# The squares behind the delta rule's key and query norms, summed by one plain float product instead of two fp32r products

**Profiler page.** The page is one execution under the profiler, slowest core; times in us unless marked ns, Lnnn a source line. Parts: engine busy times, 40 slices in busy tenths (PEclk is TensorE's granted clock), DMA queues, the critical chain, the costliest instruction groups (busy, mean ns, idle before and its releaser), DMA issues.

```text
span 2791.9 us, 38094 instructions
## 1 busy us (share of the span) xinstructions
PE 2748.7 (98%) x15488; PEld 2413.4 (86%) x15488; DVE 1946.2 (70%) x2593; ACT 1361.9 (49%) x1758; POOL 59.4 (2%) x103
## 2 busy tenths in 40 slices
PE   9999999999999999999999999999999999999998
PEld 8899888888888888888888888888888888888887
DVE  7655567778766668999998985467667656666556
ACT  5434654347444446655565644444345434444434
POOL 0000210000000000000000000000000000000000
PEclk9999999999999999999999999999999999999999
DMA  7454444565555544434443455554354555554553
GB/s 273 186 196 159 148 174 184 189 238 194 204 189 204 188 171 165 151 138 149 137 150 136 160 179 204 197 190 157 136 211 182 192 199 196 197 209 182 193 199 151
DMA packets 72847, 506.61 MB, mean 181 GB/s; under 512 B 8385, under 2 KB 8513, under 8 KB 12897
## 3 DMA queue, kind: packets, MB, share of 16 engines
q1 hardware_dynamic: 71136, 497.83, 48.1%
q0 software_dynamic: 1104, 5.90, 0.6%
q10 hardware_dynamic: 432, 0.45, 0.0%
HBM read 499.95 MB, written 2.10 MB: 180 GB/s over the span
## 4 chain that ended last, share of the span: by engine, by line
PE 86%; DVE 10%; ACT 2%; issue 1%; DMA 1%; SPq 0%; POOL 0%; DVEq 0%; ACTq 0%
PE double L1401 80%; PE bank L1401 5%; DVE wlo L2123 2%; DVE cacc L2129 2%; DVE Tn L2637 1%; ACT whi L1775 1%; DVE cst L2146 1%; PE bank L1404 0%; DVE Cm L2123 0%; DVE cst L2123 0%; DVE cacc L2126 0%; DVE gz L2123 0%; DVE AA L2129 0%; ACT TT L2010 0%; DMA vec<-in_vec 0%
## 5 line engine op out<-in xcount | busy, mean ns | idle before, releaser
L1401 PE MATMUL double<-AA,whi 128*128 128x512 f32 (+1 forms) x5008 | 1615.8, 376 | 3.7 <-DVE wlo L2123 3.6
L1775 ACT ACTIVATE whi<-raw 128x1024 fp32r<-128x1024 f32 x926 | 924.8, 1048 | 768.5 <-PE double L1401 712.7
L1401 PE MATMUL double<-AA,wlo 128*128 128x256 f32 (+1 forms) x4624 | 1276.8, 276 | 0.0
L2123 DVE TENSOR_TENSOR wlo<-raw,whi 128x1024 fp32r<-128x1024 f32 (+1 forms) x934 | 1101.0, 1215 | 191.7 <-ACT whi L1775 188.7
L1401 PEld LDWEIGHTS double<-AA,whi 128*128 128x128 f32 x5008 | 917.1, 188 | 171.2 <-DVE wlo L2123 5.2
L1401 PEld LDWEIGHTS double<-AA,wlo 128*128 128x128 f32 x4624 | 867.7, 188 | 1.3
L1401 PE MATMUL double<-whi,AA 128*128 128x512 f32 x1536 | 477.9, 386 | 0.0
L1401 PEld LDWEIGHTS double<-whi,AA 128*128 128x128 f32 x1536 | 288.1, 188 | 51.4 <-DVE wlo L2123 0.2
L1401 PE MATMUL double<-whi,BB 128*128 128x512 f32 x1024 | 309.5, 382 | 0.0
L1401 PE MATMUL double<-wlo,AA 128*128 128x512 f32 x768 | 293.7, 382 | 0.0
L1401 PEld LDWEIGHTS double<-whi,BB 128*128 128x128 f32 x1024 | 191.8, 187 | 33.8
(11 more groups left out here) (340 smaller groups left out, 1738.8 us busy)
## 6 DMA issues: line engine op xcount, KB each, us to landing
raw<-in_wall SPq DMA_DIRECT2D x462, 1024.0 KB, 4.9
raw<-in_wall SPq DMA_DIRECT2D x9, 256.0 KB, 6.4
X<-in_xT SPq DMA_DIRECT2D x1, 2048.0 KB, 11.4
Mm<-in_memT POOLq DMA_DIRECT2D x1, 2048.0 KB, 17.2
tmp<-rqk POOLq DMA_DIRECT2D x16, 128.0 KB, 2.2
mblk<-in_memT SPq DMA_DIRECT2D x8, 256.0 KB, 3.5
dec<-in_dec POOLq DMA_DIRECT2D x1, 1536.0 KB, 10.3
hs<-in_hsT SPq DMA_DIRECT2D x4, 272.0 KB, 5.4
```

Of the source, the lines that this page charges most:

```text
L1401: return q.matmul(out, lhsT, rhs, start=start, stop=stop, skip_group_check=True)
L1775: q.activation(hi_of(j)[:, c], raw[j % RAW][:, c], ACT.Copy).then_inc(S("w_hi"), 1)
L2123: return q.tensor_tensor(out, a, b, o)
```

**Old kernel.**

- median of three runs: 2793.9 us
- the profiled execution, its own time: 2793.75 us
- its span: 2791.9 us
- TensorE (PE) busy: 2748.7 us, 98%
- VectorE (DVE) busy: 1946.2 us, 70%; nine tenths or more in most of the slices between 1120 and 1600 us
- ScalarE (ACT) busy: 1361.9 us, 49%
- granted TensorE clock: 0.998 of full speed
- PE waited for DVE Cm, 1060 to 1600 us: 7.8 us in 11 waits
- PE waited for DVE Ce, same stretch: 5.8 us in 6 waits
- PE waited for ACT TT, same stretch: 3.2 us in 7 waits

**Task.**

```python
def l2_normalize(t):
    return t * lax.rsqrt(jnp.sum(t * t, axis=-1, keepdims=True) + 1e-6)

gqkv = jax.nn.silu(causal_conv(gqkv, conv_w)).astype(f32)
gq, gk, gv = jnp.split(gqkv, [GDN_HEADS * GDN_DK, 2 * GDN_HEADS * GDN_DK], axis=-1)
gq = l2_normalize(gq.reshape(b, s, GDN_HEADS, GDN_DK)) * (GDN_DK ** -0.5)
gk = l2_normalize(gk.reshape(b, s, GDN_HEADS, GDN_DK))
yg = gated_delta_chunked(gq, gk, gv, log_a, beta)
```

**Change tried.** The squares stay in their buffer in float32 and are multiplied with the plain matrix of ones in one product. The rounded copy `cacc_r`, the subtraction `cvl`, the rounded ones `ones_r` and the step between `cvq` and `cvn` go. The buffer `cacc` is given free after `cvq` and not after `cvn`.

```diff
-        r = add("cvq", (h, n), t=t, z=up("cnv_vec"), a=up("cnv_act", 2))
-        yield
-        r = add("cvl", (h, n), t=t, lo=up("cnv_vec"))
+        r = add("cvq", (h, n), t=t, z=up("cnv_vec"), a=up("cnv_act"))
+        P.cacc = ("cnv_vec", r["z"])
         yield
         b, bf = side.take()
         r = add("cvn", (h, n), t=t, b=b, bf=bf, full=up("cnv_pe"), a=up("cnv_act", 2))
         side.free(b, "cnv_act", r["a"] - 1)
-        P.cacc = ("cnv_pe", r["full"])
...
         def s_cvn(key, r):
             free(r["bf"])
-            q.wait_ge(S("ones_r"), 1)
             q.wait_ge(S("cnv_act"), at["cvq", key]["a"])
-            mm_group(bank[r["b"]][:, :], ones_r[:, :], cacc_r[:, :], start=True, stop=False)
-            q.wait_ge(S("cnv_vec"), at["cvl", key]["lo"])
-            mm_group(bank[r["b"]][:, :], ones_r[:, :], tmps_r[r["t"]][:, :], start=False, stop=True).then_inc(S("cnv_pe"), 1)
+            mm_group(bank[r["b"]][:, :], C("ones"), tmps[r["t"]][:, :]).then_inc(S("cnv_pe"), 1)
...
-        def s_begin_gdn(_, r):
-            q.wait_ge(S("ret_m"), RET_END)
-            q.activation(ones_r[:, :], C("ones"), ACT.Copy).then_inc(S("ones_r"), 1)
...
             q.activation(s, f2(qkv[key[1]]), ACT.Square).then_inc(S("cnv_act"), 1)
-            q.wait_ge(S("cnv_act"), r["a"] - 1)
-            q.activation(cacc_r[:, :], s, ACT.Copy).then_inc(S("cnv_act"), 1)
...
-        def s_cvl(key, r):
-            q.wait_ge(S("cnv_act"), at["cvq", key]["a"])
-            tt(tmps_r[r["t"]][:, :], tmps[r["t"]][:, :], cacc_r[:, :].bitcast(F32), ALU.subtract).then_inc(S("cnv_vec"), 1)
```

More of the change, by code:

```diff
@@ L104 @@
 for _name, _n in (("ident", 128), ("ones", 128), ("nones", 128), ("ntri", 128), ("upto", 128), ("beyond", 128),
-                  ("strict", 64), ("room", 128), ("eye", 64), ("below", 64), ("m2", 32), ("m4", 32), ("m8", 32),
+                  ("strict", 64), ("eye", 64), ("below", 64), ("m2", 32), ("m4", 32), ("m8", 32),
                   ("m16", 32), ("m32", 32), ("invf", 1), ("eps6", 1), ("eps5", 1), ("eps12", 1), ("sgn", 1), ("mhalf", 4)):
@@ L119, in constants @@
         "upto": p <= f, "beyond": p > f, "strict": g < r, "below": -1.0 * ((g == r) | ((r % 2 == 1) & (g == r - 1))),
-        "eye": p % 64 == f[:, 0:64], "room": np.zeros((P, P)), "mhalf": np.full((P, 4), -0.5), "sgn": np.where(np.arange(P) < 64, -1.0, 1.0)[:, None],
+        "eye": p % 64 == f[:, 0:64], "mhalf": np.full((P, 4), -0.5), "sgn": np.where(np.arange(P) < 64, -1.0, 1.0)[:, None],
         "invf": (1.0 / (np.float32(10000.0) ** (np.arange(0, 128, 2, dtype=np.float32) / np.float32(128))))[
@@ L1262, in program @@
     mrow = ar.get([P_, T], name="mrow")
-    cacc_r = place(kpos[1], [P_, 512], F32R, name="cacc_r")
-    ones_r = place(con_off + 4 * CON["room"][0], [P_, P_], F32R, name="ones_r")
     mblk = [place(kpos[n], [P_, 512], name=f"mblk{n}") for n in (0, 1, 5, 6, 3, 4, 2, 7)]
@@ L2106, in scalar_program @@
                "a7": gained("a7", lambda k: V("norm_ffn_g_2", k)), "trig": s_trig, "gab1": s_gab1, "gab2": s_gab2, "rg_sig": token_sigmoid(lambda h, m: Gt[h % 2][:, m, :]),
-               "gta_sig": token_sigmoid(None), "rtr": s_rtr, "rav": s_rav, "begin_gdn": s_begin_gdn, "cvs": s_cvs, "cvq": s_cvq, "cvn": s_cvn,
+               "gta_sig": token_sigmoid(None), "rtr": s_rtr, "rav": s_rav, "cvs": s_cvs, "cvq": s_cvq, "cvn": s_cvn,
                "gz_sig": token_sigmoid(lambda h, m: gz[m][:, :]), "gtb_sig": token_sigmoid(None), "g_dec": s_g_dec, "g_inv0": s_g_inv0, "g_down": s_g_down,
@@ L2854, in vector_program @@
                "rsc": s_rsc, "rav": s_rav, "rn": s_rn, "begin_gdn": s_begin_gdn, "conv": s_conv, "cv0": s_cv0,
-               "cv1": s_cv1, "cvv": s_cvv, "cvq": s_cvq, "cvl": s_cvl, "cvy": s_cvy, "gz": s_gz,
+               "cv1": s_cv1, "cvv": s_cvv, "cvq": s_cvq, "cvy": s_cvy, "gz": s_gz,
                "gz_in": gate_on(gdn_gate, None, "gz"), "gtb": s_token_gate, "gtb_in": gate_on(gdn_gate, "gz_in", "gtb"), "g_dec": s_g_dec,
```

**Effect.** Slower: a run takes 1.3% more time than it did.

The changed kernel takes 2829.67 us (median of four runs, 2827.29 to 2835.25) against 2794.28 us before: 35.4 us or 1.27% more, ratio 1.0127 with an interval of 1.0109 to 1.0145. The forecast was 2803 us, between 2786 and 2817.

What follows compares the result with a forecast made beforehand. TensorE was taken to bound the stage. Streaming 7 us, less 8.6 of old waits, plus 31 of new stalls, less 11/2 for VectorE and 15 of other waits gave +9 us: 2803 us, between 2786 and 2817.

Steps and rivals of the forecast that it cites:

- The price of the plain product: At the 16 norms, a plain product of 512 columns streams 0.86 us against the pair's 0.43: 7 us more.
- the pair's own waits: At the norms the old fp32r pair waits 8.6 us in all, which the change gives back.
- The new waits: At the product one slot after the squares, TensorE stalls 1.9 us per query, 2.0 per key: 31 us.
- the credit against them: In TensorE's stage, 11/2 us off for VectorE's lighter work and 15 us for waits on Cm, Ce, TT.
- The other side of the forecast: VectorE's lag has squares ready at the earlier slot: 7 us more streaming, 20 us fewer waits, 2781 us; chance of faster 0.25.

**Why the time rose more than predicted.**

**The cause.** The change drops a step from the plan, and with it the product that sums the squares moved one slot nearer to the squares. TensorE now waits for the squares at each of the 16 products, about 1.93 us at 14 of them and 31.1 us in all, and the clock falls in or behind some of these waits, which cost another 11 us. With the plain product put back in its old slot, and nothing else changed, the kernel takes 2784.6 us: 45 us less than the changed kernel and 9 us less than the one before. With the old pair of products moved one slot earlier, it takes 2871.3 us against 2794.3 us before. The place is what costs, the plain product is a gain.

Where the time of TensorE went in the delta rule, each item from the start of the record before to its own start and summed over the stage (worked out from the starts of TensorE's records; "wait filled" is the changed kernel with extra products put into the wait for the squares, "old slot" the one with the product back where it stood):

| us | before | changed | changed, wait filled | changed, old slot |
|---|---|---|---|---|
| the norms' products with what they wait for | 16.1 | 45.3 | 42.6 | 8.7 |
| weight products | 484.6 | 493.0 | 484.4 | 484.1 |
| products from TT with Mn | 23.7 | 18.8 | 18.8 | 19.1 |
| products from Ce | 10.8 | 9.2 | 9.3 | 14.5 |
| products from Cm | 29.4 | 29.4 | 29.4 | 29.4 |
| the rest | 68.6 | 66.9 | 66.9 | 68.1 |
| whole stage | 633.1 | 662.7 | 651.4 | 623.8 |

**The price of the plain product** was right. From eight plain products of the cross attention the prediction took 0.86 us for one of 512 columns, 0.43 us more than the pair. With the product in its old slot and no wait it holds TensorE up for 0.87 us (1.10 us from its start to the second weight product behind it, less the usual 0.23). The prediction set the 8.6 us of the pair's own waits against these 7 us and came out near nothing, at 1.6 us less. With the product in its old slot, the norms' and the weight products together took 492.8 us against 500.7, 7.9 us less, of which the one half-clock stretch of the kernel before can explain 1.7 us at most.

**The new waits** were forecast rightly in place and size. The prediction read the plan as asking for the product one slot after the squares, and took 1.9 us for a query and 2.0 us for a key, 31 us over eight rounds. The profile has 31.1 us in 16 waits. That the first round, where TensorE comes from weight products, added 4.0 us as well is luck.

**The step that failed is the credit against them.** The prediction took 5.5 us off because VectorE, with 11 us less to do, would have the key's squares earlier, and 15 us off because a TensorE that comes later would no longer meet the waits for Cm, Ce and TT. The first did not come at all: the waits at the key are as long as at the query, 1.93 us each behind the first round. TensorE comes to the product straight from a wait for VectorE's Cm or Ce, and the multiplication and the squares follow in a fixed order behind that: from the start of Cm to the end of the squares one query took 3.23 us before and 3.22 us in the changed kernel, so that less work on VectorE elsewhere moves both ends of the wait. Of the second, 5 us came: of 17.5 us of other waits in the stage TT lost its 3.2, Ce 1.8 of 5.8 us, Cm none (8.5 us before and after). By the starts of the table everything outside the norms' and the weight products gave back 8 us. So the credit was 20.5 us and the fact 5 us of waits, or 8 us by the starts.

**What was missing is the clock.** The prediction had no term for it. In the changed kernel TensorE's granted clock falls from 2.4 to 1.2 GHz in or behind 5 of the 16 waits, 23.9 us in all. With the waits filled by extra products these stretches went; the norm's product started about as long behind the one from Cm as in the changed kernel (2.5 and 2.6 us), and the stage took 651.4 instead of 662.7 us: 11 us, about half of the time at half clock. The Trainium skill, "TensorE: Matmul & The Clock Gate", Part 1 (the HAM clock gate), says that a hardware block sets the clock by how busy TensorE has been recently, and knows two levels; the traces agree, with granted values of 0.5 and 1.0 of full speed. At 14 of the products TensorE had waited 0.50 to 1.06 us for Cm or Ce, run four small products and waited 1.93 us when the clock could fall; it did at five of these, two queries and three keys, and what sets them apart from the other nine was not found.

**The sum put right.** The forecast's price of the products and new waits less the old waits were +29.4 us; the norms' and weight products of the kernel with the filled waits, the extra products among them, give +26.3. The credit was 8 and not 20.5 us. The clock adds 11 us. That makes the 29.5 us of the delta rule; the 5.9 us from retention come on top.

**The other side of the forecast** was that VectorE's lag sets the stage and the squares are ready at the earlier slot, for 2781 us. They never are. That the kernel with the product in its old slot takes 2784.6 us, nearly this time, bears out nothing of it.

**What is left open.** In the profiled execution of the changed kernel, retention ended 5.9 us later than before, though the change does not touch it. With the product in its old slot, the buffers at their old addresses gave the same time as the new ones (2785.8 and 2784.6 us), and the kernel with the filled waits, whose buffers lie at the changed addresses, ended retention as early as the kernel before. So this part is not laid to the addresses, and its cause was not found. It is why the delta rule explains 29.4 of the 35.4 us only. Thirteen more runs of the kernel before lay between 2793.0 and 2800.3 us, so that differences of this size also come and go without any change. Which of the waits are followed by half clock stays open as well.

**What to carry to other kernels.**

Where one plan fixes the order on every engine, taking out a step also moves what stood behind it: keep the distance between a producer and its consumer in slots, and judge the operation and its place separately. Look at what the waiting engine waited for just before: if it has just been released by the same engine that leads to its next operand, less work on that engine does not shorten the next wait, unless the work taken out stood between the two. Count short waits on a busy TensorE at more than their length: here 31 us of them, most right behind a shorter wait, cost 11 us of clock besides. If such a wait can't be avoided, products that fill it can give the clock back: here they took 14 us off the changed kernel.

**What the runs showed of the hardware.**

- The clock can fall behind short waits. In the changed kernel 14 products had waits of 0.50 to 1.06 us and of 1.93 us one behind the other (four small products between); in or behind five of them TensorE was at half clock, 23.9 us in all. With the wait of 1.93 us filled by products, none was. With waits of 2.60 us there (the old pair one slot earlier) the stretch from 1060 to 1690 us ran at a mean of 0.93. In the kernel before, seven queries had waits of 0.6 to 1.1, 0.44 to 0.47 and 1.07 us one after another, with about 3 us of weight products between the first two at the one looked at, and there was one such stretch in the whole delta rule.
- A plain float product of 128x512 in two records took 0.43 us from the first record to the second without a wait, and 0.50 to 0.53 us where its operand had only just come, at full clock.
- In parts of retention the weight products of 512 columns started 0.230 us apart in one profile and 0.221 in another, at full granted clock in both. As far as six profiles, one of each kernel, show it follows neither the addresses nor the change, and in them the end of retention lies between 1051.0 and 1057.2 us.
